# Block entries of a two-layer decoder step: norm statistics in column groups of four tiles, joined by one product in the next unit

**Profiler page.** The page is one execution under the profiler, slowest core; times in us unless marked ns, Lnnn a source line. Parts: engine busy times, 40 slices in busy tenths (PEclk is TensorE's granted clock), DMA queues, the critical chain, the costliest instruction groups (busy, mean ns, idle before and its releaser), DMA issues. The chain is left out here.

```text
span 1772.4 us, 32082 instructions
## 1 busy us (share of the span) xinstructions
PE 1721.6 (97%) x13858; PEld 1631.5 (92%) x13858; DVE 1025.3 (58%) x1234; ACT 781.9 (44%) x936; POOL 264.3 (15%) x151
## 2 busy tenths in 40 slices
PE   8999999999999999999999999999989999999998
PEld 7999999988886999999999999998887869999998
DVE  5454346868688655453364453669596874644533
ACT  5444245433275454442354432543324653644423
POOL 0112000031315002110011110000404240011100
PEclk9999999999999999999999999999999999999999
DMA  5544443544444434444434444344535363345442
GB/s 157 161 144 142 157 130 119 156 149 132 141 148 135 150 116 146 148 157 144 154 109 158 148 142 152 113 143 140 154 120 172 113 189 121 118 142 161 146 143 77
DMA packets 237495, 250.32 MB, mean 141 GB/s; under 512 B 6936, under 2 KB 221664, under 8 KB 237398
## 3 DMA queue, kind: packets, MB, share of 16 engines
q1 hardware_dynamic: 199280, 230.18, 40.8%
q10 hardware_dynamic: 38118, 18.72, 3.8%
HBM read 228.36 MB, written 20.52 MB: 140 GB/s over the span
## 5 line engine op out<-in xcount | busy, mean ns | idle before, releaser
L1082 DVE TENSOR_TENSOR WL<-RAW,WH 128x2048 fp32r<-128x2048 f32 x200 | 466.8, 2334 | 413.7 <-ACT WH L681 413.3
L1595 PE MATMUL PS<-XH,WH 128*128 128x320 f32 x2140 | 677.8, 317 | 5.3 <-ACT KF L816 2.3
L1597 PE MATMUL PS<-XH,WL 128*128 128x320 f32 x2140 | 663.1, 310 | 0.0
L1596 PE MATMUL PS<-XL,WH 128*128 128x320 f32 x2140 | 662.9, 310 | 0.0
L681 ACT ACTIVATE WH<-RAW 128x2048 fp32r<-128x2048 f32 x200 | 382.5, 1913 | 522.1 <-PE PS L1597 521.9
L1595 PEld LDWEIGHTS PS<-XH,WH 128*128 128x128 f32 x2140 | 403.3, 188 | 30.9 <-issue 16.5
L1596 PEld LDWEIGHTS PS<-XL,WH 128*128 128x128 f32 x2140 | 403.6, 189 | 2.0 <-issue 0.2
L1597 PEld LDWEIGHTS PS<-XH,WL 128*128 128x128 f32 x2140 | 403.4, 189 | 0.0
L1595 PE MATMUL PS<-HH,WH 128*128 (+1 forms) x1054 | 329.2, 312 | 1.6 <-DVE XC L1494 1.4
L1597 PE MATMUL PS<-HH,WL 128*128 (+1 forms) x1054 | 325.7, 309 | 0.0
L1596 PE MATMUL PS<-HL,WH 128*128 (+1 forms) x1054 | 325.7, 309 | 0.0
(11 more groups left out here) (303 smaller groups left out, 1557.5 us busy)
## 6 DMA issues: line engine op xcount, KB each, us to landing
RAW<-w_in SPq DMA_DIRECT2D x52, 1024.0 KB, 5.2
RAW<-ffn_w_gate SPq DMA_DIRECT2D x44, 1024.0 KB, 5.3
RAW<-ffn_w_up SPq DMA_DIRECT2D x44, 1024.0 KB, 5.3
RAW<-ffn_w_down SPq DMA_DIRECT2D x44, 1024.0 KB, 4.9
RAW<-w_out SPq DMA_DIRECT2D x16, 1024.0 KB, 4.9
SIN<-state_ssm SPq DMA_DIRECT2D x16, 512.0 KB, 4.2
ssm_sample<-SIN SPq DMA_DIRECT2D x16, 512.0 KB, 4.8
SIN<-state_hgrn ACTq DMA_DIRECT2D x12, 512.0 KB, 4.3
```

The costliest lines, as they stand in the source:

```text
L1082: V.tensor_tensor(WL[:, slot, :], RAW[:, slot, :], WH[:, slot, :].bitcast(F32), ALU.subtract).then_inc(lo_ready.sem, 1)
L1595: pe.matmul(out, wh, hi, start=first, stop=False)
L1596: pe.matmul(out, wh, lo, start=False, stop=False)
L1597: return pe.matmul(out, wl, hi, start=False, stop=last_)
```

**Timings so far.**

- time, median of 3 runs: 1773.55 us (1773.19 to 1773.87)
- profiled execution: 1774.21 us, span 1772.4 us
- granted TensorE clock, mean: 0.996
- PE busy: 1721.6 us (97%)
- DVE busy: 1025.3 us (58%)
- ACT busy: 781.9 us (44%)

**Task.**

```python
def _rmsnorm(x, w):
    xf = x.astype(jnp.float32)
    y = xf * lax.rsqrt(jnp.mean(xf * xf, axis=-1, keepdims=True) + EPS)
    return (y * w.astype(jnp.float32)).astype(x.dtype)

def _layer(x, ...):
    h = x + 0.5 * _rmsnorm(_swiglu(_rmsnorm(x, gains[0]), f1g, f1u, f1d), gains[1])
    m, s_hg, s_ssm, s_conv = _mixer(_rmsnorm(h, gains[2]), ...)
    h = h + _rmsnorm(m, gains[3])
    h = h + 0.5 * _rmsnorm(_swiglu(_rmsnorm(h, gains[4]), f2g, f2u, f2d), gains[5])
```

**Patch.** The sums over ones are made for four tiles at a time, each tile in its own group of 32 columns (two rounds, accumulated). The result, 32 equal rows for each of four groups, is copied by ScalarE into SBUF, and one product with ones joins the four groups; it stands behind the first four tiles of the next unit. The tiles are taken 0 to 7 instead of 7, 0 to 6, the sums lie in bank 4 instead of 7, the first tile is added before the second is scaled, products with the high half of a tile don't wait for its low half, and two of the three loads of the input rows share a semaphore.

```diff
-ENTRY, END = (7, 0, 1, 2, 3, 4, 5, 6), tuple(range(DT_))
+ENTRY, END = tuple(range(DT_)), tuple(range(DT_))
+STAT = 4
...
     (ScalarE, pre_norm)
-            inverse_root(l, 2 * i + 1, RINV[:], PS[:, 7, 0:T])
+            act.wait_ge(stat_ready.sem, stat_ready.after(l, 3 * i + 1))
+            copy(SQ[:, ENTRY[0]], PS[:, STAT, 0:T]).then_inc(presq_ready.sem, 1)
+            inverse_root(l, 2 * i + 1, 3 * i + 2, 32 * D, RINV[:], PS[:, STAT, 0:T])
...
     (VectorE, post_norm)
             scale(0)
             for n in range(DT_):
-                if n + 1 < DT_:
+                if n and n + 1 < DT_:
                     scale(n + 1)
                 add(n)
+                if n == 0:
+                    scale(1)
                 if n:
                     low(n - 1)
...
     (TensorE)
-            pe.wait_ge(x_rows_in[n].sem, 16)
+            pe.wait_ge(x_rows_in[min(n, 1)].sem, 32 if n else 16)
...
     (TensorE, by_arrival)
             for n, k in enumerate(ENTRY):
...
+                pe.wait_ge(rounded.sem, rounded.after(l, before + n + 1))
+                for s, b in enumerate(banks):
+                    c = slice(k * 256 + s * P, k * 256 + s * P + P)
+                    if n == 0 and s and (l or i):
+                        pe.wait_ge(scaled_ready.sem, scaled_ready.after(l, 8 * i - 6))
+                    pe.matmul(PS[:, b, 0:T], WH[:, slot, c], hi[:, k], start=(n == 0), stop=False)
+                    pe.matmul(PS[:, b, 0:T], WL[:, slot, c], hi[:, k], start=False, stop=False)
+                low_ready(n)
+                for s, b in enumerate(banks):
+                    c = slice(k * 256 + s * P, k * 256 + s * P + P)
+                    q = pe.matmul(PS[:, b, 0:T], WH[:, slot, c], lo[:, k], start=False, stop=(n == DT_ - 1))
                 if n == DT_ - 1:
                     q.then_inc(unit_done.sem, 1)
-                pe.wait_ge(presq_ready.sem, presq_ready.after(l, 8 * i + n + 1))
-                q = pe.matmul(PS[:, 7, 0:T], ONES[:], SQ[:, k], start=(n == 0), stop=(n == DT_ - 1))
+                if n % 4 == 3:
+                    pe.wait_ge(presq_ready.sem, presq_ready.after(l, 9 * i + n + 1))
+                    for j, kk in enumerate(ENTRY[n - 3:n + 1]):
+                        q = pe.matmul(PS[32 * j:32 * j + 32, STAT, 0:T], ONES[:, 0:32], SQ[:, kk], start=(n == 3), stop=(n > 3))
             q.then_inc(stat_ready.sem, 1)
 
+        def joined_stat(l, i):
+
+            pe.wait_ge(presq_ready.sem, presq_ready.after(l, 9 * i + 9))
+            pe.matmul(PS[:, STAT, 0:T], ONES[:], SQ[:, ENTRY[0]], start=True, stop=True).then_inc(stat_ready.sem, 1)
...
         def ffn(l, f, up, down):
             by_arrival(l, unit(up), (0, 1), 2 * f)
-            by_columns(l, unit(up + 1), (2, 3))
+            half_unit(l, unit(up + 1), 2, 0, range(0, 4))
+            joined_stat(l, 2 * f)
+            half_unit(l, unit(up + 1), 2, 0, range(4, 8))
+            half_unit(l, unit(up + 1), 3, 1)
             with pe.Fori(0, 5) as i:
                 pe.wait_ge(h_ready.sem, h_ready.after(l, i * 2 + (11 * f + 1)) + (1 - 2))
+                pe.wait_ge(root_ready.sem, root_ready.after(l, 4 * f + 1))
                 by_columns(l, unit(up + 2, i, 4), (4, 5))
-                pe.wait_ge(root_ready.sem, root_ready.after(l, 4 * f + 1))
...
     (TensorE, first_heads: the mixer's entry)
-                elif c < 3:
+                elif c == 1:
+                    half_unit(l, unit(U_IN + 1), 2, 0, range(0, 4), HH, HL)
+                    joined_stat(l, 1)
+                    half_unit(l, unit(U_IN + 1), 2, 0, range(4, 8), HH, HL)
+                    half_unit(l, unit(U_IN + 1), 3, 1, range(0, 8), HH, HL)
+                elif c == 2:
+                    pe.wait_ge(root_ready.sem, root_ready.after(l, 3))
                     by_columns(l, unit(U_IN + c), (2 * c, 2 * c + 1), HH, HL)
```

More of the change, by code:

```diff
@@ L305, in build @@
     params_done = sig("params_done")
-    x_rows_in = tuple(sig(f"x_rows_in{n}") for n in range(3))
+    x_rows_in = tuple(sig(f"x_rows_in{n}") for n in range(2))
     bank_free = sig("bank_free", 6)
@@ L319, in build @@
     par_ready = sig("par_ready", 1)
-    presq_ready = sig("presq_ready", 24)
+    presq_ready = sig("presq_ready", 27)
     bank_done = sig("bank_done", 3 * (DT_ - 1))
@@ L324, in build @@
     sqsum_ready = sig("sqsum_ready", 3 * (DT_ - 2))
-    stat_ready = sig("stat_ready", 6)
+    stat_ready = sig("stat_ready", 9)
     root_ready = sig("root_ready", 6)
@@ L463, in _ @@
             sp.dma_start(XROW[:, n, :], a["x_prompt"][0, n * P:(n + 1) * P, :]).then_inc(x_rows_in[n].sem, 16)
-        sp.dma_start(XROW[0:NS, 2, :], a["x_sample"].rearrange("b t d -> (b t) d")).then_inc(x_rows_in[2].sem, 16)
+        sp.dma_start(XROW[0:NS, 2, :], a["x_sample"].rearrange("b t d -> (b t) d")).then_inc(x_rows_in[1].sem, 16)
         def fetch_columns(l, w, u, c0):
@@ L723, in x_of, with inverse_root @@
             act.wait_ge(x_ready.sem, x_ready.after(l, 8 * i + n - 7) if i or l else x_ready.before)
-        def inverse_root(l, n, to, ps):
-            act.wait_ge(stat_ready.sem, stat_ready.after(l, n))
-            nc.scalar.activation(to, ps, ACT.Ln, bias=EPST[:], scale=1.0 / D).then_inc(root_ready.sem, 1)
+        def inverse_root(l, n, at, count, to, ps):
+            act.wait_ge(stat_ready.sem, stat_ready.after(l, at))
+            nc.scalar.activation(to, ps, ACT.Ln, bias=EPST[:], scale=1.0 / count).then_inc(root_ready.sem, 1)
             act.wait_ge(root_ready.sem, root_ready.after(l, n))
@@ L758, in post_norm @@
                 nc.scalar.activation(SQ[:, m], PS[:, m, 0:T], ACT.Square).then_inc(postsq_ready.sem, 1)
-            inverse_root(l, 2 * i + 2, RINV[:].rearrange("p (b t) -> p b t", b=2), PS[:, 0:2, T:T + HALF_T])
+            inverse_root(l, 2 * i + 2, 3 * i + 3, D, RINV[:].rearrange("p (b t) -> p b t", b=2), PS[:, 0:2, T:T + HALF_T])
         def ffn(l, f, up, down):
@@ L1608, in by_arrival, with low_ready @@
         def by_arrival(l, u, banks, i):
+            def low_ready(n):
+                if i == 1:
+                    pe.wait_ge(al_ready.sem, al_ready.after(l, n + 1))
+                else:
+                    pe.wait_ge(xl_ready.sem, xl_ready.after(l, SPLIT_AT[i] + n + 1))
             slot, n, _ = u
             pe.wait_ge(lo_ready.sem, lo_ready.after(l, n) + 1)
-            hi, lo, rounded, ready, before = (HH, HL, ah_ready, al_ready, 0) if i == 1 else (XH, XL, xh_ready, xl_ready, SPLIT_AT[i])
+            hi, lo, rounded, before = (HH, HL, ah_ready, 0) if i == 1 else (XH, XL, xh_ready, SPLIT_AT[i])
@@ L1629, in by_arrival, with half_unit @@
             q.then_inc(stat_ready.sem, 1)
-        def half_unit(l, u, bank, s):
+        def joined_stat(l, i):
+            pe.wait_ge(presq_ready.sem, presq_ready.after(l, 9 * i + 9))
+            pe.matmul(PS[:, STAT, 0:T], ONES[:], SQ[:, ENTRY[0]], start=True, stop=True).then_inc(stat_ready.sem, 1)
+        def half_unit(l, u, bank, s, part=range(DT_), hi=XH, lo=XL):
             slot, n, _ = u
             pe.wait_ge(lo_ready.sem, lo_ready.after(l, n) + 1)
-            for k in range(DT_):
-                q = dense(PS[:, bank, 0:T], slot, k * 256 + s * P, XH[:, k], XL[:, k], k == 0, k == DT_ - 1)
-            if s:
+            for k in part:
+                q = dense(PS[:, bank, 0:T], slot, k * 256 + s * P, hi[:, k], lo[:, k], k == 0, k == DT_ - 1)
+            if s and part[-1] == DT_ - 1:
```

**Predicted.** At five of six entries TensorE was taken as limited by tiles from VectorE and ScalarE, then by split weights. 3 x 1.45 + 2 x 0.8 - 1.2 = 4.8 us slower gave 1778.3 us, 8 in 10 between 1773.5 and 1783.0.

**Effect.** New time over old: 1.0039, so close to no change.

The changed kernel takes 1781.24 us (median of 6 runs, 1779.73 to 1781.58); the kernel before takes 1773.98 us beside it. The ratio is 1.0039, 95% interval 1.0026 to 1.0051: slower by 0.4%. The profiled execution spans 1779.7 us against 1772.4 us, 7.3 us more, although TensorE is busy less, 1717.8 against 1721.6 us.

What follows compares the result with a forecast made beforehand.

Steps and rivals of the forecast that it cites:

- the statistics come too late: Entry chain: logarithm near 1534.2 instead of 1532.61, third unit's weights at 1540.8, needed by TensorE at 1539.3.
- The saved sums don't come back: Last entry: of 4.6 us of sums only about 0.7 us returns; the rest becomes waiting for tiles, then second-unit weights.
- The forecast read TensorE as gapless: Last entry before the change: eight sums over ones, 0.29 us a pass, two passes each, without gaps.
- The FFN term: Three FFN entries: late third-unit weights lose about 1.5 us each, entered in the sum as 3 x 1.45 us.
- The earlier add: First tile of an entry: first add comes 0.4 us earlier, which only makes TensorE wait sooner.
- The first entry was to gain 1.2 us: First entry, no tiles to wait for: TensorE gains about 3 us, the chain behind the logarithm leaves about 1.2 us.
- mixer term: Two mixer entries: weights 0.9 us ahead of need, shifted by 1.6 us, cost about 0.8 us each.
- The strongest other side: Third-unit weights not late: every entry keeps 0.2 us, the first 2.5 us, near 1770 us; faster by over 0.2% given 0.1.

**Why the prediction was right.**

The forecast was slower, 1778.3 us (1773.5 to 1783.0); 1781.24 us was measured, 7.3 us more than before where 4.8 were forecast. Direction and mechanism were right, some terms were not. An entry is the start of a block, where TensorE meets the normalised tiles; the post-norm is the norm behind the block before it.

1. *The main cause, as forecast: the statistics come too late, and the weights of the third unit stand behind them.* The joined product lies behind twelve products of the second unit, so the entry's logarithm begins 1.85 us later, counted from the post-norm's logarithm (17.67 against 15.81 us). In ScalarE's order exponential, table load and high half of the third unit follow, and then VectorE's low half; it ended 0.26 us before TensorE reached the unit (1539.19 and 1539.45 in the last entry), and now TensorE waits 1.4 us for it at every FFN entry behind the first. That it is this, and not the new hand-over of the tiles, two runs show. With the joined product put before the second unit and all else as changed, the kernel took 1771.32 us, 9.9 us less. Of the 11.3 us between its profile and that of the changed kernel, 5.7 us lie in the three FFN blocks, 1.89 us each; about 3 us lie in the mixers behind their entries, where the clock and a load differed (point 5). With nothing of the change but the eighth sum of the old kernel moved to the same late place, it took 1780.01 us, with FFN blocks 1.66 to 1.67 us longer than before.

2. *The saved sums don't come back, as forecast.* Sums over ones fell from 34.4 to 13.1 us of busy time over the six entries, and TensorE now waits for tiles (25 waits, 5.0 us) and then for the second unit's weights (0.80 us at five entries). In the last entry the second product of the second unit starts 15.32 us after the post-norm's logarithm instead of 15.75: 0.4 us came back, where 0.7 us was allowed for, and the joined product behind it takes 0.5 us (from its start at 1538.51 to the second product after it at 1539.19, less the 0.15 us of the product between). The forecast read TensorE as gapless in that entry before the change. By starts it wasn't: behind most sums the next product starts about 0.30 us after the sum's start, but once it starts 0.84 us after it (1525.79 to 1526.63), so part of what the sums took was already waiting for tiles.

3. *The FFN term was sized 1.45 us each and measures 1.75 to 1.77 us*, 5.3 us for three. The forecast put the logarithm 1.6 us later, and it comes 1.85 us later. About 0.13 us of that is the first add, which has to wait for VectorE's own first scale: with the two scales put first again the logarithm came 0.13 us earlier. The earlier add was forecast as harmless, and it is a small cost. The first product after a wait also takes 0.25 us to the next one instead of 0.15 us. In the last entry, counted by second products, the joined product adds 0.53 us, the second unit's earlier start takes off 0.43 us, and the late weights hold the third unit back by 1.67 us against products without a gap: 1.77 us.

4. *The first entry was to gain 1.2 us and gained about 0.4 us.* From the first product to the second product of the third unit it takes 20.49 us instead of 20.92 us, and the same 0.43 us is left at the post-norm's logarithm. TensorE did reach the second unit 2.8 us sooner (second product 11.11 instead of 13.88 us after the first product), near the 3 us forecast; twelve products (1.76 us) and the joined product (0.53 us) then leave 0.5 us for the logarithm, and TensorE waited 1.5 us for the third unit's weights. The profiled execution gave the gain away beforehand, since its first product starts 0.7 us later (17.62 instead of 16.92 us): small transposes before it, 0.22 us from one start to the next in the kernel before, took 0.34 us. Whether the change brings that on isn't shown: the kernel with the joined product first began at 17.62 us too, the one with two scales first, which has the same start, at 16.54 us.

5. *The mixer term of 0.8 us each can't be read off the whole blocks*: they differ by +1.68 and -0.71 us, and by up to 3.4 us between the kernels that were profiled. At their entry, by VectorE's split of a later weight unit at about 295 us, the loss is 0.43 us (0.70 us late there, of which 0.27 us from the first block), and 0.46 us in the second mixer, half of the term: the third unit's low half starts 1.29 us later after the post-norm's logarithm (20.59 instead of 19.30 us), not 1.6. What differs later can be read in the traces, and isn't shown to come from the change. Both mixers of the kernel before hold a stretch in which the granted clock is 0.50 while products run (rows in the last section), and it makes each 1.5 us longer. The changed kernel has it in its first mixer; in its second one the stretch falls where TensorE waits for VectorE anyway, and costs nothing (those waits fell by 1.8 us). In its first mixer TensorE also waits twice for a load of the SSM state (0.76 and 0.30 us), which makes that block about 1.2 us longer. The kernel with the joined product first has one such stretch, at no cost, and no wait for that load.

6. The sum by the trace: 5.3 us in three FFN blocks, 1.0 us in the two mixers, 0.3 us up to the first post-norm and 0.8 us behind the last, 7.3 us. The last 0.8 us wasn't forecast. The entries alone make 5.3 + 0.9 - 0.4 = 5.8 us, against 4.8 us forecast; the other 1.5 us (the late start, the last part, the rest of the mixers) isn't shown to come from the change.

The strongest other side named in the forecast, that the weights come no later than TensorE needs them and the kernel ends near 1770 us, is near what the kernel with the joined product first does: 1771.32 us. But its entries give less than the 3.5 us named there (0.2 us at each of five, 2.5 us at the first): 0.12 to 0.15 us each, and 1.0 us at the first, 1.7 us together. In its profile some 3 us more come from the two stretches at the lower clock that slow the kernel before and not this one, so that it ends so near 1770 us is in part luck.

**What to carry to other kernels.**

Before moving work off a saturated engine, list what the other engines have queued behind its result: here a 0.5 us product could not be put off, because the split of the third unit's weights stood behind it in ScalarE's order with about 0.2 us to spare. A saved sum on TensorE is worth only the time by which TensorE is the last to be ready; where tiles and weights arrive just in time, put the freed work into that wait, as the joined product did when it stood before the second unit. A cheap test is to delay the result alone in the old kernel: it prices lateness without any of the new code. And compare profiles block by block before a whole difference is credited to an edit: two mixers here differed by 1.5 us through the granted clock alone.

**What the runs showed of the hardware that was not expected.**

The granted clock differed between executions of the same work inside the mixers. Stretches of the profile (us, PE busy and its instructions, granted clock, DMA share, GB/s): the first mixer before, then the same work with the joined product first, whose profile runs about 0.5 us ahead there; then the second mixer before and after the change, where it runs about 6 us behind:

```profile
460.00:463.00 3.00, 2.24 (x16) 0.86 0.87 301
463.00:466.00 3.00, 3.00 (x14) 0.57 0.59 175
```

```profile
460.00:463.00 3.00, 2.73 (x22) 1.00 0.63 213
463.00:466.00 3.00, 3.00 (x24) 1.00 0.60 172
```

```profile
1386.00:1389.00 3.00, 3.00 (x18) 0.69 0.02 5
1389.00:1392.00 3.00, 3.00 (x17) 0.74 0.37 75
```

```profile
1392.00:1395.00 3.00, 3.00 (x24) 1.00 0.02 5
1395.00:1398.00 3.00, 3.00 (x22) 1.00 0.35 76
```

A clock between 0.50 and 1.00 is the mean of a stretch that holds both levels (1.2 and 2.4 GHz). Before the first fall TensorE had waited 1.95 us, until 460.76; before the second it was listed busy 3.00 of the 3 us from 1383 us. Each cost 1.5 us: the part of the first mixer from 460.76 us to the wait at 496.15 us takes 35.39 us before and 33.86 us with the joined product first (460.27 to 494.13); in the second mixer 42.00 us before (1376.15 to 1418.15) stand against 40.47 us after (1382.06 to 1422.53).

At the end it differed too, in nearly the same work. TensorE's last transposes, before and then after (there twelve stand in one row):

```profile
1766.48 0.88 PE L2044 MATMUL PS<-IDENT,X 128*128 128x128 f32 x6 [0.85 <-DVE X L1224]
1767.74 0.88 PE L2044 MATMUL PS<-IDENT,X 128*128 128x128 f32 x6 [0.38 <-DVE X L1224]
```

```profile
1773.13 2.81 PE L2072 MATMUL PS<-IDENT,X 128*128 128x128 f32 x12 [0.85 <-DVE X L1227]
```

In the changed kernel the granted clock was 0.78 from 1771 to 1775 us and 0.50 from 1775 to 1779 us, the lower of the two levels (1.2 of 2.4 GHz), after TensorE had been busy 2.70 of the 4 us from 1767 us; before it stayed at 1.00 to the last transpose, with TensorE busy 2.27 and 1.23 of the 4 us from 1763 and from 1767 us. The last part takes 13.52 us instead of 12.75 us. It is no mark of the change: the old kernel with its last sum late shows 0.50 and 13.45 us too, and the changed kernel with two scales first 1.00 and 12.77 us.
